# The first gate products of tiles 0 and 1 issued in the last step of the scan ahead of them

## The edit

The generator of each sum is now made before the scan and handed to it. In the last step of the scans of tile 0 and of tiles 1 to 3, three and two pairs of gate products stand behind the products of the short convolution, in the same stream, merged with the scan of the last group. They take their banks from `lo`; their sigmoids (`gates`) still come behind the last `ynorm`. The scan's weight in the merge of that step goes from 1.8 to 2.8 and 1.6. The third sum is left as it is.

```diff
@@ -45,6 +45,8 @@
 NR0 = 11
 ARENA = 18144
 AHEAD_GATES = (4, 3, 2)
+EARLY_GATES = (3, 2, 0)
+SLAST = (2.8, 1.6)
 GATE_BUFFERS = (4, 3, 2)
 IDLE = {("at", 2): 14, ("at", 3): 2}
 AHEAD = 2
@@ -225,7 +227,7 @@
         yield True
 
 
-def plan_scan(pl, A, q, t0, t1):
+def plan_scan(pl, A, q, t0, t1, gates):
     nt, m0, n, nr, chunks = group(t0, t1)
     nc_ = len(chunks)
     pl.add("phase", ("mixer", q))
@@ -347,27 +349,36 @@
             pl.add("ynorm", q, 0, v=vc(1792))
         if step == 1 and q == 0:
             pl.add("xnorm")
-        yield from merge(pl, (pipeline(lead, {} if step else {1: steps, 3: decay, 5: first_spreads}), 0.001), (scan(step - 1) if step else None, SX))
+        units = pipeline(lead, {} if step else {1: steps, 3: decay, 5: first_spreads})
+        if step == G:
+            units = itertools.chain(units, until("apart", gates))
+        yield from merge(pl, (units, 0.001), (scan(step - 1) if step else None, SLAST[q] if step == G else SX))
     pl.add("phase", ("scanned", q))
 
 
 def plan_sum(pl, A, q):
     nt, nr, off, first = columns_of(q)
+
+    def gate_products(j, early=False):
+        pl.load(("wgate", q, j), A["wgate"][j], 2048, ("pe", "oprod", q, j, 1))
+        pl.take(("oprod", q, j, 0), "lo" if early else "hi", ("act", "gates", q, j))
+        for k in range(2):
+            pl.add("oprod", q, j, k, p=mmc(nr))
+            if k == 0 or early:
+                yield True
+        if not early:
+            pl.add("gates", q, j)
+            yield True
+
+    for j in range(EARLY_GATES[q]):
+        yield from gate_products(j, True)
     if q < 2:
+        yield "apart"
         pl.stage = ("late", q)
         pl.add("ynorm", q, 1, v=nt * vc(256))
-
-    def gate_products(j):
-        pl.load(("wgate", q, j), A["wgate"][j], 2048, ("pe", "oprod", q, j, 1))
-        pl.take(("oprod", q, j, 0), "hi", ("act", "gates", q, j))
-        for k in range(2):
-            pl.add("oprod", q, j, k, p=mmc(nr))
-            if k == 0:
-                yield True
+    for j in range(EARLY_GATES[q]):
         pl.add("gates", q, j)
-        yield True
-
-    for j in range(AHEAD_GATES[q] - 1):
+    for j in range(EARLY_GATES[q], AHEAD_GATES[q] - 1):
         yield from gate_products(j)
     if q == 2:
         yield "gated"
@@ -762,8 +773,8 @@
             yield from until(word, choose_)
 
     def main(pl):
-        scan = [plan_scan(pl, A, q, t0, t1) for q, (t0, t1) in enumerate(SCANS)]
         sums = [plan_sum(pl, A, q) for q in range(3)]
+        scan = [plan_scan(pl, A, q, t0, t1, sums[q]) for q, (t0, t1) in enumerate(SCANS)]
         choose = [plan_choose(pl, A, q, t0, t1, done) for q, (t0, t1) in enumerate(GROUPS)]
         yield from scan[0]
         yield from sums[0]
```

## The computation

```python
u = rmsnorm(h, ln_mix[l]) * valid
proj = u @ w_in[l]
z, xs, bs, cs, dt, sb, sc, sx, gates = jnp.split(proj, split_idx, axis=-1)
y_ssd = ssd_branch(z, xs, bs, cs, dt, valid, ...)   # convolution, chunked scan, group norm, @ w_out
y_sc = shortconv_branch(sb, sc, sx, sc_conv_w[l], sc_w_out[l])
g = jax.nn.sigmoid(gates.astype(jnp.float32))
merged = (g[..., :D_MODEL] * y_ssd + g[..., D_MODEL:] * y_sc).astype(x.dtype)
h = h + merged @ w_o[l]
u = rmsnorm(h, ln_ffn[l]) * valid
ff = peer_ffn(...)          # each row gathers 8 x 16 rows of expert_u and of expert_v
h = h + ff
```

## The kernel as it stood

| | |
|---|---|
| time, median of 3 runs | 2385.66 us (2385.27 to 2389.16) |
| span of the profiled execution | 2541.9 us (no time of its own beside the span) |
| mean granted TensorE clock in it | 0.898 |
| PE busy | 2151.2 us (85%) |
| DVE busy | 1499.3 us (59%) |
| ACT busy | 653.7 us (26%) |
| POOL busy | 1020.5 us (40%) |
| DMA | 839.81 MB, mean 330 GB/s |
| chain that ended last | PE 60%, DVE 15%, issue 10%, ACT 6%, POOL 5% |

### Its profile

One profiled execution on the slowest core, in us unless ns is written; L12 is line 12 of the kernel. 1 busy time (PEld: TensorE's weight loads), 2 busy tenths in 40 slices (PEclk: granted clock), 3 DMA queues, 4 the chain that ended last, 5 costly groups with the idle time before them and its releaser, 6 DMA issues.

```text
span 2541.9 us, 29123 instructions
## 1 busy us (share of the span) xinstructions
PE 2151.2 (85%) x10694; PEld 1516.7 (60%) x10694; DVE 1499.3 (59%) x3505; ACT 653.7 (26%) x1838; POOL 1020.5 (40%) x1028
## 2 busy tenths in 40 slices
PE   8999998999999986996675366276879799999998
PEld 7999785666666975874431254221366555545695
DVE  3441179999999368647454677710067665886321
ACT  6772235566555121001010101110122000001220
POOL 0000014555665113435566554566544544772000
PEclk8999999999998997998886567578887899999999
DMA  6767568999999978999999888999978998998485
GB/s 237 245 231 240 215 254 298 404 397 393 390 377 337 378 274 320 398 356 380 363 394 361 308 335 320 366 343 364 409 307 323 411 348 313 412 412 355 157 316 173
DMA packets 196750, 839.81 MB, mean 330 GB/s; under 512 B 22000, under 2 KB 22384, under 8 KB 164864
## 3 DMA queue, kind: packets, MB, share of 16 engines
q0 software_dynamic: 147456, 536.94, 54.8%
q1 hardware_dynamic: 43808, 290.72, 30.6%
q10 hardware_dynamic: 5344, 10.29, 1.3%
HBM read 835.70 MB, written 2.16 MB: 330 GB/s over the span
## 4 chain that ended last, share of the span: by engine, by line
PE 60%; DVE 15%; issue 10%; ACT 6%; POOL 5%; another core or an unknown queue 3%; DMA 2%; ACTq 0%; DVEq 0%; SPq 0%
PE ps L1200 59%; DVE rows L2745 7%; POOL rows L1172 5%; DVE ps L2769 1%; DMA rows<-in_pv,eidxT 1%; DVE h L2769 1%; DVE arena L2297 1%; DMA wr<-in_wso 1%; ACT arena L1734 1%; ACT L1871 1%; ACT arena L1865 0%; DMA wr<-in_wgate 0%; ACT L1801 0%; DVE arena L2359 0%
## 5 line engine op out<-in xcount | busy, mean ns | idle before, releaser
L1172 POOL DMA_INDIRECT rows<-in_pu,eidx x512 | 485.3, 948 | 936.6 <-DVE dots L2745 368.7
L1200 PE MATMUL ps<-arena,wr 128*128 128x128 f32 (+4 forms) x3968 | 771.9, 354 | 26.0 <-DMA wr<-in_wso 9.2
L1200 PEld LDWEIGHTS ps<-arena,wr 128*128 128x128 f32 x3968 | 606.9, 195 | 168.6 <-issue 27.3
L2745 DVE CUSTOM_DVE_ANT_0 rows<-rows,ps 128x1024 f32<-128x1024 f32 x512 | 594.0, 1217 | 11.3 <-DMA rows<-in_pu,eidx 5.5
L1200 PE MATMUL ps<-hT,wr 128*128 128x128 f32 (+2 forms) x1600 | 369.7, 390 | 44.6 <-issue 41.3
L1172 POOL DMA_INDIRECT rows<-in_pv,eidx x256 | 289.2, 1130 | 207.0 <-DVE h L2769 101.4
L1200 PEld LDWEIGHTS ps<-hT,wr 128*128 128x128 f32 x1600 | 262.5, 199 | 148.7 <-issue 57.6
L1172 POOL DMA_INDIRECT rows<-in_pv,eidxT x256 | 245.7, 960 | 142.9 <-issue 68.6
L1200 PE MATMUL ps<-rows,wz 128*32 128x512 f32 x1024 | 180.7, 778 | 78.5 <-DMA rows<-in_pv,eidxT 57.1
L1200 PE MATMUL ps<-wr,arena 128*128 128x256 f32 (+2 forms) x704 | 180.7, 412 | 2.1 <-ACT arena L1943 2.1
L2769 DVE SCALAR_TENSOR_TENSOR h<-rows,wgt,h 128x1024 f32<-128x1024 f32 x132 | 169.0, 1280 | 5.7 <-DMA rows<-in_pv,eidx 4.8
(11 more groups left out here) (403 smaller groups left out, 2258.3 us busy)
## 6 DMA issues: line engine op xcount, KB each, us to landing
wr<-in_wg SPq DMA_DIRECT2D x48, 1024.0 KB
wr<-in_wgu SPq DMA_DIRECT2D x33, 1024.0 KB
wr<-in_wgate SPq DMA_DIRECT2D x24, 1024.0 KB
wr<-in_wso SPq DMA_DIRECT2D x24, 1024.0 KB
wr<-in_wq SPq DMA_DIRECT2D x16, 1152.0 KB
wr<-in_wsc SPq DMA_DIRECT2D x16, 1024.0 KB
wr<-in_wqku SPq DMA_DIRECT2D x15, 1024.0 KB
wr<-in_wdn SPq DMA_DIRECT2D x14, 1024.0 KB
```

Of the source, the lines that this page charges most:

```text
L1172: e.indirect_dma_start(ring[slot_of[i]], None, A[table], bass.IndirectOffsetOnAxis(ap=index[:, t, k:k + 1], axis=0)).then_inc(gathered[slo ...
L1200: return e.matmul(o, l, r, start=start, stop=stop, skip_group_check=True)
L2745: e.tensor_tensor_reduce(row, row, wide[:], 1.0, 0.0, MUL, ADD, dots[:, k:k + 1]).then_inc(*dve.up(*u))
```

## Measured

The edit hardly moved the run time (+0.24%).

| | before | after |
|---|---|---|
| time, median of 18 runs each | 2384.75 us (2375.14 to 2389.16) | 2389.89 us (2382.61 to 2396.89) |
| ratio, 95% interval | | 1.0024 (1.0013 to 1.0036) |
| span of the profiled execution | 2541.9 us | 2383.2 us |
| mean granted TensorE clock in it | 0.898 | 0.935 |
| PE busy | 2151.2 us (85%) | 2072.3 us (87%) |

The kernel became slower, by about 5.7 us (0.0024 of 2384.75; 3.1 to 8.6 by the interval; the two medians themselves lie 5.1 us apart). The execution whose profile stands above for the kernel before was a disturbed one: nothing behind 905 us is read from it, and a second profile of that kernel, with a span of 2386.0 us, was taken. The changed file has eleven lines more, so L1200 there is L1211 here, L1399 is L1410, L1674 is L1685.

A forecast was written before the change was run, and what follows sets the result against it. TensorE was taken to bound the first scan's end, the VectorE and ScalarE chain the second's between 768 and 809 us. Savings of 0 + 5 + 6 = 11 us from 2385.66 gave 2375 us, between 2364 and 2388.

The forecast's parts named there:

- The first scan was to come out even: First scan's end: three pairs fill VectorE waits, saving about 3 us; a wait of about the same size opens; net zero.
- In the second scan TensorE was said to have little to do between 768 and 809 us: Second scan's end: chain runs through VectorE and ScalarE; two pairs, about 8 us, move into TensorE's supposedly idle stretch.
- About 5 of 8 us were to be kept behind the last y: Second scan's end: two moved pairs, about 8 us, less the norm's chain laid bare in their place; about 5 us kept.
- The exposed chain: Second scan, behind the last y: norm's chain, with a 1.28 us square root, laid bare; about 5 of 8 us kept.
- Most of a 9.49 us wait for a gate weight was to go, 6 us: After the second scan: earlier loads remove most of TensorE's 9.49 us wait for a gate weight, 6 us more saved.
- the 30 of the forecast: Second scan: the ring's slots of the two early gates come free some 30 us earlier, so next loads start earlier.
- The way to the other side: Strongest way to a slower kernel: held-up second early pair plus respread expert rows, about 2393 us; slower given chance 0.12.
- A second early pair held up by a convolution bank: On TensorE, the pair waits behind a bank VectorE empties late, holding up the scan's products by some 8 us.
- Expert rows respread over the changed stages: Second part of the slower way: expert rows, respread over the changed stages, eat the rest, for about 2393 us.

The follow-up runs named there:

- the second profile of the change: The whole change run once more against the kernel before, on the chip of the run with one pair left behind: 2389.33 us, ratio 1.0028 (1.0008 to 1.0048).

## Review

### Why the prediction was wrong

Forecast were 11 us less, 2375 us; measured were 5.7 us more (3.1 to 8.6). The main cause: the gate products had not been late work on TensorE, they had been the cover for a chain on the other two engines. With that cover gone TensorE waits 6.3 us at the first sum and 6.7 us at the second. What was gained ahead of the waits was less than they cost: the first scan had less room for the products than they take, and in the second VectorE, which sets the pace there, got its work in another order and ended it 2.6 us later. The experiment that shows the first part leaves one pair of products (3.7 us) behind each scan: the wait at the first sum falls from 6.29 to 2.28 us, that scan's end comes 4.4 us sooner, and the kernel took 2383.89 us where the whole change took 2389.33 beside it. The second part is read from the traces alone.

**The first scan was to come out even.** The prediction had about 3 us of waits filled and a wait of about the same size opened. The mechanism was right, the sizes were not. This is the chain on ScalarE in the changed kernel (timeline of ACT; columns start, us, line, operation, shape, count, idle before):

```profile
204.35 1.06 ACT L1893 ACTIVATE st<-st,arena 128x64 f32<-128x64 f32 x4 [7.18 <-PE ps L1211]
...
207.16 0.42 ACT L1909 ACTIVATE junk<-arena 128x256 f32<-128x256 f32 x1 [0.95 <-DVE arena L2390]
...
207.69 1.28 ACT L1685 ACT_TABLE_LOAD   x1
208.99 0.20 ACT L1685 ACTIVATE sm<-sm 128x1 f32<-128x1 f32 x1
...
209.30 1.28 ACT L1944 ACT_TABLE_LOAD   x1
210.59 0.94 ACT L1944 ACTIVATE arena<-ps 128x256 f32<-128x256 f32 x3
```

The scan's last product ends at 204.31 us (203.66 + 0.65 in the timeline of PE). ScalarE scales its part of y, VectorE adds and multiplies (the gap of 0.95 us), the square is summed, the table for the square root is loaded, then the one for the sigmoid, 1.28 us each, and only the first sigmoid, at 210.59, empties the bank that the second group of transposes takes. They start at 211.03, 6.7 us after the product. For a switch to a different table set the Trainium skill, "ScalarE: Activation LUTs", What ACT_TABLE_LOAD costs, gives about 1283 ns for the load and about 1380 ns of drain; the trace agrees on the load, but shows no such drain: the next activation starts 0.02 us behind it (207.69 + 1.28 = 208.97, 208.99). In all, the three pairs, 11 us, put off the scan's last product by 5.2 us and took 4.0 us off behind it, by the second profile of the kernel before. So the step had 5.8 us of room where about 3 had been forecast, and 7.0 us came to light behind it where about 3 had been forecast. Against the mean of four profiles with the first scan as it was, the first sum's products come 1.4 us later, not even.

A part of the 7.0 us is the banks. Of the twelve transposes that wait, the kernel's text ties only the last four to the closing of the norm; the other eight wait for nothing but their banks, which the early pairs took from `lo`, where y's transposes take theirs, and which the sigmoids empty behind the norm. With other banks, or with the sigmoids ahead of the norm, these eight could have run inside the wait. That was not tried, so what the banks cost is open.

**In the second scan TensorE was said to have little to do between 768 and 809 us.** This step failed, and it was a misreading of the view. The chain of waits ran through VectorE and ScalarE there, which says that they ended last, not that TensorE was idle. The stretches of the kernel before say how busy each engine was (columns: stretch, its length, then busy us and instructions of PE, PEld, DVE, ACT and POOL, the granted PE clock, the DMA share and GB/s):

```profile
768.00:801.00 33.00, 32.32 (x130) 20.92 (x128) 29.84 (x46) 15.88 (x53) 18.00 (x16) 1.00 0.97 373
801.00:813.00 12.00, 9.39 (x33) 7.00 (x34) 11.48 (x18) 7.49 (x30) 5.24 (x5) 0.57 0.89 316
```

PE was busy for 32.32 of the 33 us up to 801, mostly with the short convolution's products. Its timeline has the real waits:

```profile
762.60 5.32 PE L1200 MATMUL ps<-arena,wr 128*128 128x384 f32 x16
...
798.83 1.00 PE L1200 MATMUL ps<-arena 128*128 128x64 f32 x8
...
801.10 0.55 PE L1348 MATMUL ps<-con,rows 128*128 128x128 f32 x3 [0.77 <-DVE rows L2356]
802.69 0.74 PE L1200 MATMUL ps<-rows 128*128 128x128 f32 x2 [1.04 <-DVE st L2374]
...
805.01 0.69 PE L1376 MATMUL ps<-con,eidxT 128*128 128x128 f32 x2 [0.73 <-ACT arena L1848]
805.49 1.81 PE L1200 MATMUL ps<-arena 128*128 128x64 f32 x8
...
808.99 1.22 PE L1200 MATMUL ps<-arena 128*128 128x256 f32 x2 [0.73 <-DVE arena L2356]
...
812.20 1.17 PE L1200 MATMUL ps<-st,rows 128*128 128x256 f32 x2
...
821.87 1.47 PE L1399 MATMUL ps<-con,arena 128*128 128x128 f32 x12
...
824.20 14.46 PE L1200 MATMUL ps<-arena,wr 128*128 128x128 f32 x128
...
846.43 3.84 PE L1200 MATMUL ps<-arena,wr 128*128 128x128 f32 x32 [0.69 <-DMA wr<-in_wgate]
```

Behind 801 us they are 0.77, 1.04, 0.73 and 0.73 us, 3.3 us together, all for VectorE and ScalarE. The same stretch in the changed kernel:

```profile
760.77 5.32 PE L1211 MATMUL ps<-arena,wr 128*128 128x384 f32 x16
...
798.33 5.52 PE L1211 MATMUL ps<-arena,wr 128*128 128x128 f32 x48
...
804.02 1.95 PE L1211 MATMUL ps<-arena,wr 128*128 128x128 f32 x16
...
806.68 1.00 PE L1211 MATMUL ps<-arena 128*128 128x64 f32 x8
...
809.92 0.70 PE L1211 MATMUL ps<-arena 128*128 128x256 f32 x2 [1.75 <-ACT arena L1899]
...
812.93 1.17 PE L1211 MATMUL ps<-st,rows 128*128 128x256 f32 x2
...
821.58 2.82 PE L1410 MATMUL ps<-con,arena 128*128 128x128 f32 x12 [6.68 <-ACT arena L1944]
824.19 14.82 PE L1211 MATMUL ps<-arena,wr 128*128 128x128 f32 x128
...
846.46 3.73 PE L1211 MATMUL ps<-arena,wr 128*128 128x128 f32 x31 [0.39 <-DMA wr<-in_wgate]
```

The pairs (798.33 and 804.02, 7.5 us) run ahead of the last chunk's y, and the scan's last product ends 53.3 us (812.93 + 1.17 - 760.77) after the first line of the fence, where it was 50.8 us (812.20 + 1.17 - 762.60). Their length is not what put it off: behind them TensorE still waits 1.75 us, and with one pair moved in place of two the scan ended as late, after 53.7 us. VectorE sets the pace here, and its work came in another order. This is the timeline of DVE in the kernel before (its second profile), where L2769 are passes over rows of the experts:

```profile
789.86 0.69 DVE L2359 TENSOR_TENSOR arena<-arena 128x512 f32<-128x512 f32 x1 [0.86 <-ACT arena L1871]
790.47 1.28 DVE L2769 SCALAR_TENSOR_TENSOR h<-rows,wgt,h 128x1024 f32<-128x1024 f32 x1
...
814.07 0.42 DVE L2379 TENSOR_TENSOR arena<-arena,rows 128x256 f32<-128x256 f32 x1
```

And in the changed kernel, where these passes are L2780:

```profile
790.49 0.69 DVE L2370 TENSOR_TENSOR arena<-arena 128x512 f32<-128x512 f32 x1 [0.86 <-ACT arena L1882]
792.37 0.43 DVE L2356 TENSOR_TENSOR arena<-arena,xf 128x256 f32<-128x256 f32 x1 [1.19 <-ACT arena L1859]
...
794.77 0.69 DVE L2370 TENSOR_TENSOR arena<-arena,rows 128x512 f32<-128x512 f32 x1 [1.57 <-ACT arena L1882]
...
797.88 1.28 DVE L2780 SCALAR_TENSOR_TENSOR h<-rows,wgt,h 128x1024 f32<-128x1024 f32 x1
...
817.25 0.43 DVE L2390 TENSOR_TENSOR arena<-arena,rows 128x256 f32<-128x256 f32 x1
```

From the first line to the end of the last, the scan's last pass over y, VectorE takes 24.6 us before and 27.2 us after, 2.6 us more. Before, four passes over rows follow the first line at once, and VectorE has no wait up to the last line; in the changed kernel it goes on to the next chunk, for which ScalarE is not ready, waits 1.19 and 1.57 us, and takes the four rows only at 797.88. All four profiles with a pair moved into the second scan have these two waits, none of the four others has them. The plan deals the rows out over the cost of each stage, and this stage now holds the pairs as well: that is the likely reason, but the order of the rows was not tried by itself.

**About 5 of 8 us were to be kept behind the last y.** From the end of the last product to the first product behind the transposes the changed kernel takes 10.1 us (824.19 - 814.10), the kernel before 10.8 (824.20 - 813.37). What was kept is 0.7 us, against 2.6 lost ahead of it. The exposed chain had been priced at about 3 us, from one table load of 1.28 us; this term was too small, for it is 6.68 us of idle PE, and the twelve transposes behind it take 2.82 us instead of 1.47.

**Most of a 9.49 us wait for a gate weight was to go, 6 us.** This failed too, by the same misreading. 9.49 us is the time of the transfer, and TensorE ran its products through most of it: its own waits there were 1.46 us for an output weight and 0.69 us for the gate weight in the kernel before, 1.43 and 0.39 us after, and 1.42 and 2.04 us in the second profile of the change. The load of that gate weight is issued when its slot is released, at 836.90 us before and at 837.26 us in the changed kernel. The loads that take the slots of the early pairs did start sooner, the first at 802.10 us where it was 818.49, about 16 us and not the 30 of the forecast; but this one waits for a product that stands behind the transposes, and the transposes came no sooner.

**The way to the other side** that the prediction named had two parts. A second early pair held up by a convolution bank did not come: the early pairs ran without a wait, and with the other banks alone, in the order of before, the kernel took 2383.58 us, ratio 0.9992 (0.9975 to 1.0010). Expert rows respread over the changed stages did come, in the second scan: four of them no longer fill the time in which VectorE now waits 1.19 and 1.57 us.

**What stays open.** The traces show 2.9 to 3.2 us, 1.4 at the first sum and 1.5 to 1.8 at the second, close to the lower end of the interval. Behind the second sum's transposes all engines do the same in the same order in both kernels, and nothing there could be told from the scatter between executions (1555 to 1570 us). The mean granted clock does not carry the rest: over 18 and 12 executions of the changed kernel it was 0.932 and 0.931, over 29 and 23 of the kernel before 0.931 both times. The other 2.5 to 2.8 us may be noise or may open there; no run tells which.

### What to carry to other kernels

Work that stands between the last product of one stage and the first use of its norm can be the cover for a chain on the other engines, here of 6.7 us: with 3.7 us of products left there the first sum came 3.1 us sooner than before, with none 1.4 us later. A row of the chain of waits shows who ended last, not who was idle, so the room for moved work is read from that engine's own timeline: TensorE was busy for 32.3 of the first 33 us that were taken for open. Where a plan deals out work by cost, work moved on one engine can reorder another, so look at the engine that sets the pace: VectorE lost 2.6 us here while TensorE had room. A transfer in the chain is its flight, and only the idle time ahead of the product that needs it can be saved.

### What the hardware showed that was not expected

The granted TensorE clock fell to its lower level, 1.2 GHz, around the new wait in the changed kernel (columns as in the stretches above):

```profile
204.00:211.00 7.00, 0.75 (x6) 0.43 (x4) 2.64 (x10) 5.65 (x16) 0.00 (x0) 0.72 0.22 94
211.00:214.00 3.00, 2.97 (x14) 2.97 (x15) 0.00 (x0) 3.00 (x13) 0.00 (x0) 0.51 0.00 0
```

In the second of these stretches, behind 6.29 us of idle, the granted clock is 0.51 and twelve transposes take 2.82 us. But it also fell where PE had short waits only: between 801 and 813 us of the kernel before it was 0.57, with PE busy for 9.39 of 12 us and no wait longer than 1.04 us, and eight matmuls of 64 columns took 1.81 us there against 1.00 us at full clock (798.83 and 805.49 in the timeline above). In the changed kernel, with the moved products in that stretch, it was 0.93, and such a group took 1.00 us (806.68). That may be why the two pairs, 7.5 us, found room where the waits were 3.3 us; it was not tried by itself.
